# One transformer layer on eight cores: queries as whole float32 products, six key units projected early, and another layout of the last pair's stage

## The diff under test

The query weights are no longer split: TensorE multiplies the own tokens by the loaded float32 tile, one product for three. The own tokens' transfer moves to the front of its queue. The first pair's key weights are split one head earlier, and six of the sixteen key units of the first pair run at the end of attention. In the last pair's groups the slots are laid out anew: sums, variances and output gate of the first heads run in banks of the chain, groups earlier; the first half of the memory's transposition too; feature banks are handed over by halves; and four units of the recurrence's projection are made there in place of two, in the feature banks.

```diff
+def first_pair_keys(nc, m, weights, k0, k1):
+    n = weights.at["K", 0]
+    weights.split.ready(nc.tensor, n)
+    wh, wl = weights.split.parts(n)
+    for k in range(k0, k1):
+        product(nc, m.PS[:, 0, :], (wh[:, k], wl[:, k]), (m.xh[:, k, 0:HALF], m.xl[:, k, 0:HALF]), k == 0, False)
...
             pool.dma_start(cols[:, :], d["cols"]).then_inc(cols_in, 16)
+            pool.dma_start(m.own_late[:, :, :], d["xT"][:, :, OWN0 - 1:S]).then_inc(own_in, 16)
...
                 for k in range(KT):
                     split.ready(pe, at["Q", k])
-                    wh, wl = split.parts(at["Q", k])
+                    if k == 0:
+                        pe.wait_ge(own_in, 16)
+                    w = split.loaded(at["Q", k])
                     for half in range(2):
                         hs = slice(half * HALF, (half + 1) * HALF)
-                        last = product(nc, PS[:, 2 + half, :], (xh[:, k, OWN0:S], xl[:, k, OWN0:S]),
-                                       (wh[:, 0, hs], wl[:, 0, hs]), k == 0, k == KT - 1)
+                        last = mm(PS[:, 2 + half, :], m.own_late[:, k, 1:OWN + 1], w[:, 0, hs], start=k == 0,
+                                  stop=k == KT - 1)
...
             project_gate(1, KT // 2, KT)
+            pe.wait_ge(lora_mixed, 1)
+            first_pair_keys(nc, m, weights, 0, 2)
             turn_output(DA_HEADS - 1)
+            first_pair_keys(nc, m, weights, 2, weights.KEYS_BEFORE)
...
-        DA_AT, A_AT, B_AT, TURN_AT, CK_AT = 5, 13, 23, (22, 31), (32, 33, 34, 35, 36, 37, 38, 39, 40, 41, 42, 42, 43, 44, 45, 46)
-        RW_AT = 47
+        DA_AT, A_AT, B_AT, TURN_AT, CK_AT, RW_AT = 2, 10, 18, 26, 27, (43, 44, 45, 47)
...
+        SUMS_AT = GROUPS - G - 3
+        MEMORY_AT = GROUPS - 3
...
+            def late_half_free(m, half):
+                if m == 0:
+                    pe.wait_ge(feat_ready, 2 * PAIRS - 1 + half)
+                else:
+                    pe.wait_ge(late_out, 2 * m - 1 + half)
...
             def own_sums():
-                pe.wait_ge(feat_ready, 2 * PAIRS)
                 pe.wait_ge(y_out, PAIRS // 2)
-                mm(PS[:, F_BANK[0], :], m.c(C_HMEAN), y_flat, start=True, stop=True).then_inc(y_mean_mm, 1)
-                mm(PS[:, F_BANK[1], :], m.c(C_HSUM), y_rk, start=True, stop=True).then_inc(y_bonus_mm, 1)
+                mm(PS[:, CHAIN, :], m.c(C_HMEAN), y_flat, start=True, stop=True).then_inc(y_mean_mm, 1)
+                mm(PS[:, CHAIN + 1, :], m.c(C_HSUM), y_rk, start=True, stop=True).then_inc(y_bonus_mm, 1)
...
+            def beside_decay(n):
+                if n == SUMS_AT:
+                    own_sums()
+                elif n == SUMS_AT + 1:
+                    own_variances()
+                elif n == SUMS_AT + 2:
+                    own_gate()
+                elif n == MEMORY_AT:
+                    turn_memory(0, CHAIN)
+
+            def beside_decay_taken(n):
+                if n == SUMS_AT:
+                    pe.wait_ge(y_centered, 1)
+                    pe.wait_ge(y_bonus_used, 1)
+                elif n == SUMS_AT + 1:
+                    pe.wait_ge(y_rstd, 1)
+                elif n == SUMS_AT + 2:
+                    pe.wait_ge(y_up_out, 1)
+                elif n == MEMORY_AT:
+                    pe.wait_ge(mem_scaled, 1)
...
+            for half in range(2):
+                lora_half(0, half)
+                for u in range(0 if half else weights.KEYS_BEFORE, KT):
+                    project_unit("K", 0, half * KT + u)
...
+    KEYS_BEFORE = 6
...
-        self.LATE = [(name, k) for name in ("da", "gate_a", "gate_b", "ck") for k in range(KT)] + [("rw", 0), ("rw", 1)]
+        self.LATE = [(name, k) for name in ("da", "gate_a", "gate_b", "ck") for k in range(KT)] + [("rw", k) for k in range(KT // 2)]
```

More of the change, by code:

```diff
@@ L325, in ahead @@
         def ahead(h):
-            return [at["K", h]] if h < DA_HEADS else [at["lora"]] if h == DA_HEADS else []
+            return [at["K", h]] if h < DA_HEADS else [at["lora"]] if h == DA_HEADS else [weights.at["K", 0]]
         extra_raw = sb("extra_raw", [P, len(weights.EXTRA), D])
@@ L664, in _ @@
             store_output(DA_HEADS - 1)
-            split.hi(act, weights.at["K", 0])
         @block.vector
@@ L698, in _ @@
             chain.link(v.tensor_scalar(neglam, neglam, -LAM_INIT, None, ALU.add))
-            for k in range(2, KT):
-                split.lo(dve, at["Q", k])
             split.wait_used(dve, at["Q", KT - 1])
@@ L760, in _ @@
             mix_gate(1, "mu_gate2")
-            split.lo(dve, weights.at["K", 0])
 def recurrence_stage(nc, m, d, lora, weights):
@@ L897, in recurrence_stage @@
         y_vals = own_v[:, :, :].rearrange("p a n -> p (a n)")[:, 0:YH]
-        y_squares = key[:, 0:YH]
-        y_gate = run[:, :, :].rearrange("p c n -> p (c n)")[:, 0:YH]
+        y_gate = key[:, 0:YH]
         gate_up = weights.gate_up
@@ L1118, in late_product, with turn_memory @@
                 for half in range(2):
+                    if k == 0:
+                        late_half_free(m_, half)
                     last = product(nc, PS[:, F_BANK[half], :], left, (wh[:, 0, halves(half)], wl[:, 0, halves(half)]),
                                    k == 0, k == KT - 1)
+                    if k == KT - 1 and half == 0:
+                        last.then_inc(late_mm, 1)
                 last.then_inc(split.used, 1)
-            def turn_memory(part):
+            def turn_memory(part, bank):
                 if part == 0:
                     pe.wait_ge(mem_normed, MT_)
-                pe.wait_ge(gate_out, part + 1)
+                else:
+                    late_half_free(3, 0)
                 for j in range(KT // 2):
+                    if part and j == KT // 4:
+                        late_half_free(3, 1)
                     k = part * KT // 2 + j
                     for t in range(MT_):
-                        last = turn(PS[:, F_BANK[j // 2], (j % 2) * MEM + t * P:(j % 2) * MEM + (t + 1) * P],
+                        last = turn(PS[:, bank + j // 2, (j % 2) * MEM + t * P:(j % 2) * MEM + (t + 1) * P],
                                     mem[:, t, k * P:(k + 1) * P], m.c(C_IDENT))
@@ L1159, in cross_key_unit @@
                     split.ready(pe, n)
[L1160 to L1164, removed]
+                if half == 0 and k == 0:
+                    pe.wait_ge(mem_scaled, 2)
                 if half == 0 and k % (KT // 2) == 0:
@@ L1168, in cross_key_unit @@
                 for f in range(KT // 2):
+                    if half and k == 0 and f % 2 == 0:
+                        pe.wait_ge(ck_out, 1 + f // 2)
                     fs = slice(f * P, (f + 1) * P)
@@ L1172, in cross_key_unit @@
                                    shared=True)
+                    if k == KT - 1 and f == 1:
+                        last.then_inc(late_mm, 1)
                 if k % 2:
@@ L1183, in mixed_unit @@
                 for half in range(2):
-                    last = product(nc, PS[:, FRONT + half, :], (weights.actT[0][:, k, :], weights.actT[1][:, k, :]),
+                    if k == 0:
+                        pe.wait_ge(ck_out, 3 + half)
+                    last = product(nc, PS[:, F_BANK[half], :], (weights.actT[0][:, k, :], weights.actT[1][:, k, :]),
                                    (wh[:, 0, halves(half)], wl[:, 0, halves(half)]), k == 0, False)
@@ L1192, in fill @@
                 if i == PAIRS:
[L1193 to L1204, removed]
+                    if slot == TURN_AT:
+                        turn_memory(1, F_BANK[0])
+                    elif CK_AT <= slot < CK_AT + 2 * KT:
+                        cross_key_unit((slot - CK_AT) // KT, (slot - CK_AT) % KT)
+                    elif slot in RW_AT:
+                        mixed_unit(RW_AT.index(slot))
                     elif slot in LATE_SLOT:
@@ L1461, in group @@
                 next_decay(n)
+                beside_decay(n)
                 fill_slots(0, 1)
@@ L1573, in scale_prev_receptance, with late_half @@
                              scale=m.col("mu_r", i)).then_inc(r_scaled, 1)
+            def late_half(m_, half):
+                if half:
+                    split.wait_used(act, at[("da", "gate_a", "gate_b", "ck", "ck")[m_], (KT, KT, KT, KT // 2, KT)[m_] - 1])
+                else:
+                    act.wait_ge(late_mm, m_ + 1)
             def late_step(slot):
@@ L1578, in late_step @@
                     split.hi(act, at[LATE[LATE_SLOT.index(slot) + 2]])
-                if slot in (16, 18):
-                    t = (slot - 16) // 2
+                if slot == 0:
+                    act.wait_ge(keyed, 2 * PAIRS)
+                    act.wait_ge(y_up_mm, 1)
+                    a.copy(y_gate, PS[:, CHAIN + 1, :]).then_inc(y_up_out, 1)
+                    a.copy(attn_parts[0][:, :, :], m.attn_out[:, :, :]).then_inc(attn_hi, 1)
+                elif slot in (11, 14):
+                    t = (slot - 11) // 3
                     act.wait_ge(mem_var, t + 1)
```

(96 more changed lines are left out.)

139 lines of the change are left out of this document (52 added, 87 removed).

## The program it belongs to

```python
proj = x @ w_in                                   # S = 1024 tokens, D = 1024
da_q, da_k, da_v, rw_cols, gate_cols = split(proj)
o = diff_attention(da_q, da_k, da_v, lam, bias)   # 8 heads, causal
y_da = rms_norm(o) @ w_da_proj
rw_cols = rw_cols + shift_mu * (token_shift(rw_cols) - rw_cols)
y = rwkv7_recurrence(r, decay, k, v, -kk, kk * a) # 16 heads of 64
y = group_norm(y) * lnx_g + lnx_b + bonus
y_rw = (y * g_out) @ w_rw_proj
mixed = sigmoid(gate_a) * y_da + sigmoid(gate_b) * y_rw
x = layer_norm(ALPHA * x + mixed @ w_mix_out)
m = layer_norm(mem)                               # 256 memory tokens
ck, cv = split(m @ w_ckv)
x = layer_norm(ALPHA * x + cross_attention(x @ w_cq, ck, cv) @ w_co)
x = layer_norm(ALPHA * x + (silu(x @ w_gate) * (x @ w_up)) @ w_ffn_out)
```

## Baseline

| what | us or share |
|---|---|
| median of 3 runs | 1054.95 (1051.36 to 1060.53) |
| profiled execution | 1049.78 |
| its span, slowest core | 1048.2 |
| cores' spans | 1036.4 to 1048.2 |
| TensorE busy | 956.2 (91%) |
| VectorE busy | 587.5 (56%) |
| ScalarE busy | 479.8 (46%) |
| GpSimd busy | 274.1 (26%) |
| TensorE clock granted, cores | 0.973 to 0.982 |

### One profiled run, no edit

One profiled execution on the slowest core, in us unless ns is written; L12 is line 12 of the kernel. 1 busy time (PEld: TensorE's weight loads), 2 busy tenths in 40 slices (PEclk: granted clock), 3 DMA queues, 4 the chain that ended last, 5 costly groups with the idle time before them and its releaser, 6 DMA issues. The chain is left out here.

```text
span 1048.2 us, 29801 instructions; the slowest of 8 cores (1036.4 to 1048.2 us)
## 1 busy us (share of the span) xinstructions
PE 956.2 (91%) x11168; PEld 728.0 (69%) x11168; DVE 587.5 (56%) x1002; ACT 479.8 (46%) x751; POOL 274.1 (26%) x688
## 2 busy tenths in 40 slices
PE   7999899999798999999999999997888898879995
PEld 6877668778576676767676767765668676657773
DVE  4111356555253556555555555575763477578885
ACT  4111324433444536263535353544654455557773
POOL 0200100000014555555555655564510000000000
PEclk9999899999899999999999999999989999989999
DMA  8811730100524222222222222245883399579990
GB/s 227 180 41 41 167 80 22 40 21 1 141 54 104 39 48 38 47 39 48 38 46 44 47 47 45 42 106 159 268 270 127 102 325 328 171 240 312 293 318 21
DMA packets 142395, 123.89 MB, mean 118 GB/s; under 512 B 71552, under 2 KB 112272, under 8 KB 142256
## 3 DMA queue, kind: packets, MB, share of 16 engines
q1 hardware_dynamic: 122864, 109.60, 36.1%
q0 software_dynamic: 2064, 6.62, 3.2%
q10 hardware_dynamic: 17328, 5.77, 2.6%
HBM read 115.13 MB, written 6.83 MB: 116 GB/s over the span
## 5 line engine op out<-in xcount | busy, mean ns | idle before, releaser
L276 PE MATMUL PS<-x_high,high 128*128 128x512 f32 x400 | 176.1, 440 | 4.0 <-DVE low L260 3.0
L278 PE MATMUL PS<-x_high,low 128*128 128x512 f32 x400 | 158.2, 396 | 0.0
L277 PE MATMUL PS<-x_low,high 128*128 128x512 f32 x400 | 157.9, 395 | 0.0
L260 DVE TENSOR_TENSOR low<-late_raw,high 128x1024 fp32r<-128x1024 f32 (+1 forms) x105 | 125.6, 1207 | 46.6 <-ACT high L254 44.1
L254 ACT CAST high<-late_raw 128x1024 fp32r<-128x1024 f32 (+1 forms) x105 | 107.3, 1032 | 47.0 <-PE PS L278 43.9
L2120 POOL TENSOR_TENSOR substitution_term<-blocks_inverted,blocks 64x15 f32<-64x15 f32 (+7 forms) x240 | 90.7, 378 | 86.9 <-DMA blocks<-maps_out 54.6
L276 PEld LDWEIGHTS PS<-x_high,high 128*128 128x128 f32 x400 | 75.5, 189 | 49.1 <-issue 31.5
L2122 POOL TENSOR_TENSOR blocks_inverted<-blocks_inverted,substitution_term 64x15 f32<-64x15 f32 (+7 forms) x240 | 87.9, 366 | 34.4
L278 PEld LDWEIGHTS PS<-x_high,low 128*128 128x128 f32 x400 | 75.7, 189 | 17.5
L277 PEld LDWEIGHTS PS<-x_low,high 128*128 128x128 f32 x400 | 76.1, 190 | 9.8
L276 PE MATMUL PS<-high,turned_high 128*128 128x512 f32 (+1 forms) x160 | 65.1, 407 | 9.9 <-DVE low L260 5.2
(11 more groups left out here) (340 smaller groups left out, 2043.9 us busy)
## 6 DMA issues: line engine op xcount, KB each, us to landing
raw<-in_w_in SPq DMA_DIRECT2D x31, 512.0 KB, 4.6
late_raw<-in_w_ffn_in SPq DMA_DIRECT2D x25, 512.0 KB, 6.1
late_raw<-in_w_in SPq DMA_DIRECT2D x16, 512.0 KB, 13.6
late_raw<-in_w_ckv SPq DMA_DIRECT2D x15, 512.0 KB, 11.1
more_raw<-in_w_ffn_in SPq DMA_DIRECT2D x15, 512.0 KB, 6.5
late_raw<-in_w_ffn_out SPq DMA_DIRECT2D x15, 512.0 KB, 7.5
extra_raw<-in_w_in SPq DMA_DIRECT2D x13, 512.0 KB, 6.4
maps_out<-update_maps ACTq DMA_DIRECT2D x32, 128.0 KB, 2.7
```

What stands on the lines that cost most here:

```text
L260: self.nc.vector.tensor_tensor(low, self.view(self.raw, self.raw_of[n], shape), high, ALU.subtract).then_inc(self.lo_out, 1)
L276: mm(out, left[0], right[0], start=start, stop=False, skip_group_check=shared)
L277: mm(out, left[0], right[1], start=False, stop=False, skip_group_check=shared)
L278: return mm(out, left[1], right[0], start=False, stop=stop, skip_group_check=shared)
```

## Expected

TensorE was taken to bound nearly every stretch (busy 956.2 of 1048.2 us). Queries 3.5, end of attention 3.5 and last pair 4 made 11 us off 1054.95: 1044 us, from 1034 to 1055 in 8 cases of 10.

## On the chip

Run time went up by 0.56%.

| | before | after |
|---|---|---|
| median of 21 runs, us | 1054.3 (1050.19 to 1152.01) | 1060.35 (1054.74 to 1109.32) |
| ratio of after to before, 95% interval | | 1.0056 (1.0034 to 1.0079) |
| spans of the profiled execution, slowest core, us | 1048.2 | 1053.1 |
| mean span of the eight cores, us | 1044.0 | 1045.8 |
| TensorE busy, us | 956.2 | 963.1 |

What follows compares the result with a forecast made beforehand.

Steps and rivals of the forecast that it cites:

- The gain of 4 us forecast for the last pair: Last pair's groups: sums, variances and output gate move, banks free by halves; about 2.2 + 3.5 less 1.7, so 4 us.
- the 2.15 us wait for the sums: Last pair: TensorE's wait for ScalarE goes as sums, variances and output gate leave that place; about 2.2 us gained.
- waits for the feature banks: Last pair: banks freed by halves should halve some five waits like the 1.38 us one; about 3.5 us gained.
- four new waits: Groups before the last pair's old place: TensorE waits for other engines there, taking 1.7 us off the gain.
- The gain of 3.5 us forecast for the queries: Query products: 16 whole ones replace 48, costing about 3.4 us more; vanished waits and 3.1 us repay it, less transfer wait.
- the 4.34 us and the 1.20 us should go: Queries: TensorE's waits for a split weight (4.34 us) and the next split keys (1.20 us) vanish without query-weight splits.
- The gain of 3.5 us forecast for the end of attention: Before the pair stage: six key units, 18 products of 4.2 us, fill TensorE's 6.57 us idle time; about 3.5 us gained.
- The strongest way to the other side: Whole kernel: new waits add 8.6 us, queries 3.4 us, other gains taken back; 1067 us; slower by over 1% given 0.09.

## Afterwards

### Why the prediction was wrong

**The outcome and its main cause.** The kernel became 0.56% slower (1.0056, interval 1.0034 to 1.0079) where 1%, 11 us, faster was forecast. The main cause is the order of TensorE's work at the start of the own tokens' stage. The change moved two units of the recurrence's projection, which had stood there, into the recurrence stage, and put cross-value units of twice the size in their place, ahead of the variance product and of the output gate's products. These units wait for their split, the group norm's chain waits behind them, and ScalarE splits the second unit only after the variance: a circle of waits of 2.08 and 3.91 us. From the stage's start to the cross scores the mean of the cores rose from 69.9 to 79.2 us, though the stage had less to do, and TensorE's waits in it from 7.4 to 15.0. With only the variance product moved ahead of the first such unit and the gate's ahead of the second, the kernel took 0.9929 (0.9900 to 0.9958) of the time before and the stretch 68.4 us. The granted clock up to the gate's products was 1.00 before the change and 0.69 after it, over 19.4 us; with the better order it was 0.69 as well, over 8.8 us, so the clock alone does not explain the loss.

**The gain of 4 us forecast for the last pair failed, and with it the step that turned the sign.** The forecast counted the 2.15 us wait for the sums, waits for the feature banks, and a price for four new waits. It put the opening of the own tokens' stage, which the diff rewrites, at nothing and gave no reason; that opening lost 9.4 us. Nor did I compare the new slots of the projection's units with the places in the queue where their weights are asked for. In the last pair's groups, the first grew from 29.6 to 33.3 us: a unit came three slots earlier, its transfer stood behind the gather of the maps, and TensorE waited up to 6.8 us. With two transfers moved ahead of the gather the wait came back as one of 5.4 to 8.5 us for ScalarE, which stood at the next missing tile with a finished result to copy; with all seven moved the group took 27.1 us and the kernel 1.0004 (0.9970 to 1.0038) of the time before.

The new waits, which I feared, cost little: the three groups that now hold the sums, variances and gate grew by 0.4, 0.9 and 0.4 us, products included; the fourth wait stands in the second group of the last pair. The second and third groups of the last pair grew by 2.7 and 3.2 us, but TensorE's waits in them by only 0.4 and 0.5; the rest is work moved forward from the last group and products at the lower clock behind a wait. The last group shrank by 7.0 us, 2.9 of them waits. That is near what halved waits for the feature banks were to give (3.5 us), so this term was not the one that missed; no run tried it alone. What causes the waits of 2.45 and 3.10 us for VectorE's inverse in those two groups stays open, since no run took them away.

**The gain of 3.5 us forecast for the queries failed.** The work was sized about right (0.86 us for a whole product against 0.93 forecast and 0.68 for three split ones). What failed was "the 4.34 us and the 1.20 us should go". The first wait was put down to a split, but ScalarE itself had waited 4.93 us for a transfer there: with no split left TensorE waits 4.51 us, for the transfer. I took a transfer as landing about as fast as a buffer came free; the one that counted took 9.6 us. Holding the raw buffers until the product also starts it later. The second wait is for the split of the next keys, which VectorE makes behind its additions of the bias, and it was 1.20 us in every trace. With the queries put back alone the kernel took 0.9964 (0.9931 to 0.9998) of the time before, with the better order in both kernels 0.9885 against 0.9929. The mean span of the cores fell by 4.3 and 4.8 us with that, while the queries' own stretch shows only 0.5 to 1.8 us; the rest of the price is not located.

**The gain of 3.5 us forecast for the end of attention had the right mechanism and too small a size:** it is 8.2 us on the mean. The gap before the recurrence stage fell from 6.57 to 0.97 us, and I had left out the clock: behind the old gap it was 0.72 for 9 us, behind the new one it is 1.00.

**Not in the sum:** the repeated groups. The stretch up to the first group without a next pair lost 4.8 us in this pair of executions, and 0.8 to 3.7 us in five others with the same code there. TensorE's waits for ScalarE's copies of turned tokens, 6.6 to 6.7 us in seven places on every core, are gone in all six; with the layout of before put back they were 6.8 to 6.9 us on every core again, and the stretch took 376.9 us. So the layout removes them. Within it, the change moves a table load and a scaling on ScalarE one slot later, and that slot behind these copies; that this is the part which counts was not tried alone.

**The strongest way to the other side** was told as 1067 us, from four new waits of 2.15 us each and from queries that pay for their extra work in full because the old gap comes back. The gap did come back (4.51 us for 4.34), the four waits did not cost that, and the place that cost most was not in it.

With the layout of before and the other two parts kept, the kernel took 0.9939 (0.9904 to 0.9973): the change as a whole held a gain, and its last part spent it.

### What to carry to other kernels

When a unit of work changes its slot, look up where its transfer stands in the issuing queue and which copies stand behind its split on an in-order engine; a moved wait comes back on the next engine until all of the transfers have moved. Keep the small products of a serial chain ahead of long units whose inputs are still being prepared: they fill the wait for free. A wait that is named after a cast or a subtraction may be a transfer's: follow it one step back before counting it as saved, and judge the stages by all cores, and by more than one execution, when the time is that of the slowest: a stretch whose code was the same took 371.6 to 375.6 us on the mean of the cores in six executions.

### What the runs showed of the hardware

- A float32 product of 128x128 by 128x512 shows as two instructions and takes 0.86 us from start to start at full clock, where the three split products take 0.68. The Trainium skill, "FP8 and Floating Point Precision", "TensorE Precision Notes", gives four passes for true float32; four thirds of 0.68 would be 0.91 as an estimate from that, near the measured 0.86.
- The cores reach the end of one stage at different times, though all do the same work. In five executions with whole queries the stretch from the bias product to the end of the queries took 21.6 to 28.1 us over 40 cores, and the cores of one execution lay 5.4 to 6.5 us apart at most; in three with split queries it took 19.8 to 26.0 us over 24 cores, 2.6 to 4.8 us apart within one. The metric takes the slowest core, so a wider spread costs more than its mean. What makes a core's transfers late here was not tried.
- A transfer of 512 KB took 9.6 us from its issue to the start of its product with others in flight beside it, in an execution whose transfers into these two buffers took 6.1 us at the median (page, `extra_raw` from `in_w_in`, 13 transfers).
